# A mixture-of-experts block: down projection in three fp32r passes, with low parts written over the weights

## The diff under test

The down projection is computed in the same three fp32r passes as gate and up. High parts have eight places instead of four, in the two buffers that held high and low chunks; low parts are written in place over the weights in the ring, through a second name for the same memory. VectorE subtracts two chunks in one instruction. The hidden rows get a low part as well. The four subtractions of expert 0 that Pool made are VectorE's. All slots are free only when TensorE has used them. VectorE takes the results of an expert from PSUM one expert later than before, and its token numbering is at other places of its program.

```diff
+        ring_at = -(-nc.sbuf_base // 32) * 32
         ring = sb("ring", [P, 6, PIECE])
+        ring_low = nc.alloc_sbuf_tensor_at("ring_low", [P, 6, PIECE], F32R, offset=ring_at)
...
-        high = sb("high", [P, KD * T + D], F32R)
-        low = sb("low", [P, KD * T + D], F32R)
-        work = sb("work", [P, 3 * F])
+        high = sb("high", [P, KD * T + D + F], F32R)
+        low = sb("low", [P, KD * T + D + F], F32R)
+        work = sb("work", [P, 2 * F])
...
-        wchunk = [part[:, 0:KD * T].rearrange("p (b n) -> p b n", b=4) for part in (high, low)]
-        xselT = [part[:, KD * T:].rearrange("p (k j) -> p k j", k=KD) for part in (high, low)]
+        wsplit = [part[:, KD * T:KD * T + D].rearrange("p (b k m) -> p b k m", b=2, k=4) for part in (high, low)]
+        chunk_high = [part[:, i * D:(i + 1) * D] for part in (high, low) for i in range(4)]
+        pair_high = [part[:, i * 2 * D:(i + 1) * 2 * D] for part in (high, low) for i in range(2)]
...
+        def first_piece(kind, e):
+
+            if kind == GU:
+                return 0 if isinstance(e, int) and e == 0 else 12 * e - 4
+            return 12 * e + 8 if isinstance(e, int) and e == E - 1 else 12 * e + 16
+
+        def first_phase(kind, e, odd):
+
+            if isinstance(e, int):
+                return first_piece(kind, e) % 8
+            return (0 if odd else 4) if kind == GU else (4 if odd else 0)
+
+        def slot_of(kind, e, odd, half=0):
+
+            if kind == DOWN:
+                return 5 if odd else 2
             if isinstance(e, int) and e == 0:
-                return (4, 5), [(slot_in[4], 16), (slot_in[5], 16)]
+                return 4 + half
+            return (0 if odd else 3) + half
...
             def refill(e, s):
-                sp.wait_ge(gu_low, 8 * e - 12)
+                sp.wait_ge(piece_pe, 12 * e - 24)
                 gate_up(e, 0, s)
-                sp.wait_ge(gu_low, 8 * e - 8)
+                sp.wait_ge(piece_pe, 12 * e - 20)
                 gate_up(e, 1, s + 1)
-                sp.wait_ge(y_pe, e - 2)
+                sp.wait_ge(piece_pe, 12 * e - 16)
                 down(e - 1, s + 2)
...
-            for k in range(4):
-                pool.wait_ge(gu_high, k + 1)
-                nc.gpsimd.tensor_tensor(wchunk[1][:, k], ring_k[4][:, k, :], as_f32(wchunk[0][:, k]),
-                                        ALU.subtract).then_inc(gu_low, 1)
...
+            def split(kind, e, odd, pieces):
+
+                for k in pieces:
                     if k % 4 == 0:
-                        act.wait_ge(*waits[k // 4])
-
-                    if not (isinstance(e, int) and e == 0 and k < 4):
-                        act.wait_ge(chunk_pe, 8 * e + k - 3)
-                    nc.scalar.activation(wchunk[0][:, k % 4], ring_k[slots[k // 4]][:, k % 4, :],
-                                         ACT.Copy).then_inc(gu_high, 1)
+                        act.wait_ge(*landed(kind, e, odd, k // 4))
+                    first = first_piece(kind, e)
+                    if not (isinstance(first, int) and first + k < 8):
+                        act.wait_ge(piece_pe, first + k - 7)
+                    to = chunk_high[(first_phase(kind, e, odd) + k) % 8]
+                    nc.scalar.activation(to, ring_k[slot_of(kind, e, odd, k // 4)][:, k % 4, :],
+                                         ACT.Copy).then_inc(piece_high, 1)
...
+            def expert(e, odd):
+
+                split(GU, e, odd, range(6, KD))
+                if not (isinstance(e, int) and e == 0):
+                    split(DOWN, e - 1, not odd, range(KF))
+                split(GU, e + 1, not odd, range(2))
                 silu(e)
-                if not last:
-                    sel_copy(e + 1)
-                    split(e + 1, range(4), *gate_up_place(e + 1, not odd))
+                sel_copy(e + 1)
+                split(GU, e + 1, not odd, range(2, 6))
                 hid_copy(e)
...
+            def split_low(kind, e, odd, pairs):
+
+                for i in pairs:
+                    first = first_piece(kind, e)
+                    dve.wait_ge(piece_high, first + 2 * i + 2)
+                    k, slot = 2 * i % 4, slot_of(kind, e, odd, i // 2)
+                    at = (first_phase(kind, e, odd) + 2 * i) % 8 // 2
+                    two = lambda ap: ap.rearrange("p k n -> p (k n)")
+                    V.tensor_tensor(two(low_k[slot][:, k:k + 2, :]), two(ring_k[slot][:, k:k + 2, :]),
+                                    as_f32(pair_high[at]), ALU.subtract).then_inc(pair_low, 1)
...
+            def hidden_low(e):
+                dve.wait_ge(hidT_ok, e + 1)
+                V.tensor_tensor(hidT[1].rearrange("p k j -> p (k j)"), bank[4][:],
+                                as_f32(hidT[0].rearrange("p k j -> p (k j)")), ALU.subtract).then_inc(hidT_low, 1)
+
+            def expert(e, odd, stored_rows=None):
+                if not (isinstance(e, int) and e == 0):
+                    hidden_low(e - 1)
+                if not (isinstance(e, int) and e < 2):
+                    rows(e - 2, 1 if odd else 0, stored_rows)
+                split_low(GU, e, odd, range(2, 4))
+                if not (isinstance(e, int) and e == 0):
+                    split_low(DOWN, e - 1, not odd, range(2))
+                hidden(e)
+                split_low(GU, e + 1, not odd, range(1))
+                tokens_low(e + 1)
+                split_low(GU, e + 1, not odd, range(1, 2))
...
+            def piece(kind, e, odd, k, left, to, halves=(0, 1)):
+
+                hi = chunk_high[(first_phase(kind, e, odd) + k) % 8]
+                lo = low_k[slot_of(kind, e, odd, k // 4)][:, k % 4, :]
+                for q, (a, w) in enumerate(((0, hi), (0, lo), (1, hi))):
+                    for h in halves:
+                        last = mm(bank[to + h][:], left[a][:, k, :], w[:, h * HALF:(h + 1) * HALF],
+                                  start=k == 0 and q == 0, stop=k == (KD if kind == GU else KF) - 1 and q == 2)
+                return last
+
+            def gate_up(e, odd):
 
                 for k in range(KD):
                     if k % 4 == 0:
                         pe.wait_ge(sel_low, 2 * e + k // 4 + 1)
-                    pe.wait_ge(gu_low, 8 * e + k + 1)
-                    for q, (a, w) in enumerate(((0, 0), (0, 1), (1, 0))):
-                        for h in range(2):
-                            last = mm(bank[h][:], xselT[a][:, k, :], wchunk[w][:, k % 4, h * F:(h + 1) * F],
-                                      start=k == 0 and q == 0, stop=k == KD - 1 and q == 2)
-                    last.then_inc(chunk_pe, 1)
-
-            def down(slot, halves=(0, 1)):
-                for h in halves:
+                    if k % 2 == 0:
+                        pe.wait_ge(pair_low, (0 if isinstance(e, int) and e == 0 else 6 * e - 2) + k // 2 + 1)
+                    piece(GU, e, odd, k, xselT, 0).then_inc(piece_pe, 1)
...
-            def down_rows(e, slot, value):
-                pe.wait_ge(slot_in[slot], value)
-                pe.wait_ge(hidT_ok, e + 1)
-                down(slot).then_inc(y_pe, 1)
+            def down_rows(e, odd):
+                pe.wait_ge(hidT_low, e + 1)
+                for k in range(KF):
+                    if k % 2 == 0:
+                        pe.wait_ge(pair_low, 6 * e + 8 + k // 2 + 1)
+                    piece(DOWN, e, odd, k, hidT, 2).then_inc(piece_pe, 1)
```

More of the change, by code:

```diff
@@ L111, in hybrid_block @@
         silu_g, hid = work[:, 0:F], work[:, F:2 * F]
-        hidT = work[:, 2 * F:3 * F].rearrange("p (k j) -> p k j", k=KF)
+        hidT = [part[:, KD * T + D:].rearrange("p (k j) -> p k j", k=KF) for part in (high, low)]
+        over_hidT = yflat[:, 2 * D:2 * D + F].rearrange("p (k j) -> p k j", k=KF)
+        squares = yT[:, :, 0:P]
         pool_w_sb = work[:, 0:NG * P].rearrange("p (g d) -> p g d", g=NG)
         h2 = [mixbuf[:, 0:D], mixbuf[:, D:2 * D], work[:, 0:D], mixbuf[:, 0:D]]
-        gated = work[:, D:D + HALF]
         scoreT = yflat[0:E, 0:T]
@@ L118, in hybrid_block @@
         hT = [part[:, 0:KD * T].rearrange("p (k t) -> p k t", k=KD) for part in (high, low)]
-        wsplit = [part[:, KD * T:].rearrange("p (b k m) -> p b k m", b=2, k=4) for part in (high, low)]
-        wchunk = [part[:, 0:KD * T].rearrange("p (b n) -> p b n", b=4) for part in (high, low)]
-        xselT = [part[:, KD * T:].rearrange("p (k j) -> p k j", k=KD) for part in (high, low)]
+        wsplit = [part[:, KD * T:KD * T + D].rearrange("p (b k m) -> p b k m", b=2, k=4) for part in (high, low)]
+        chunk_high = [part[:, i * D:(i + 1) * D] for part in (high, low) for i in range(4)]
+        pair_high = [part[:, i * 2 * D:(i + 1) * 2 * D] for part in (high, low) for i in range(2)]
+        xselT = [part[:, KD * T:KD * T + D].rearrange("p (k j) -> p k j", k=KD) for part in (high, low)]
         as_f32 = lambda ap: ap.bitcast(F32)
         ring_k = [ring[:, s, :].rearrange("p (k n) -> p k n", k=4) for s in range(6)]
```

(156 more changed lines are left out.)

8 lines of the change are left out of this document (3 added, 5 removed).

## The program it belongs to

```python
h = modulate(rmsnorm(x, norm1_g), sh1, sc1)          # x: 512 tokens x 1024, float32
proj = h @ w_in                                       # 1024 -> 2048
y_mix = concat(short_gated_conv(...), multiscale_pool(...))
x = x + g1 * (y_mix @ w_out)
h2 = modulate(rmsnorm(x, norm2_g), sh2, sc2)
combine = route(h2, w_router, router_bias)            # 16 experts, two for each token
for e in range(16):
    g, u = split(h2 @ w_gate_up[e])                   # 1024 -> 2 x 512
    y = (silu(g) * u) @ w_down[e]                     # 512 -> 1024
    out = out + combine[:, e] * y
x = rmsnorm(x + g2 * out, final_g)
```

## Baseline

| what | value |
|---|---|
| median of 3 runs | 587.85 us (587.0 to 588.67) |
| span of the profiled execution | 585.9 us |
| TensorE matmul busy | 489.2 us, 83% |
| VectorE busy | 410.2 us, 70% |
| ScalarE busy | 252.6 us, 43% |
| Pool busy | 128.5 us, 22% |
| data moved | 167.36 MB, mean 286 GB/s |

### Profiler output for the unedited kernel

One profiled execution on the slowest core, in us unless ns is written; L12 is line 12 of the kernel. 1 busy time (PEld: TensorE's weight loads), 2 busy tenths in 40 slices (PEclk: granted clock), 3 DMA queues, 4 the chain that ended last, 5 costly groups with the idle time before them and its releaser, 6 DMA issues.

```text
span 585.9 us, 6140 instructions
## 1 busy us (share of the span) xinstructions
PE 489.2 (83%) x2123; PEld 354.5 (61%) x2123; DVE 410.2 (70%) x497; ACT 252.6 (43%) x341; POOL 128.5 (22%) x125
## 2 busy tenths in 40 slices
PE   0447999999899861689999999999999999999800
PEld 0345777777677641576766676667766776667300
DVE  0777579997797988577675657665776567665446
ACT  3534333232444460265464545555564546463102
POOL 3022445665444233100001000101010101000150
PEclk9957999999999995689999999999999999999965
DMA  8999523756937250658899999999999999945184
GB/s 274 411 391 393 206 106 144 287 190 242 400 142 271 118 214 2 252 184 318 311 355 365 397 371 367 397 401 378 373 380 410 379 371 367 375 163 180 51 316 171
DMA packets 47507, 167.36 MB, mean 286 GB/s; under 512 B 3552, under 2 KB 4096, under 8 KB 47488
## 3 DMA queue, kind: packets, MB, share of 16 engines
q1 hardware_dynamic: 39104, 143.15, 65.1%
q0 software_dynamic: 6384, 22.57, 10.0%
q10 hardware_dynamic: 2000, 1.38, 0.8%
HBM read 154.52 MB, written 12.58 MB: 285 GB/s over the span
## 4 chain that ended last, share of the span: by engine, by line
PE 73%; DVE 14%; DMA 3%; issue 3%; ACT 3%; POOL 2%; SPq 0%; POOLq 0%; DVEq 0%; ACTq 0%
PE bank L1280 31%; PE bank L1287 19%; PE bank L1192 11%; PE bank L1234 5%; DVE acc L709 4%; PE bank L1268 3%; DVE work L872 2%; DMA x_sb<-in_x_dram 2%; POOL low L390 2%; DVE low L803 1%; PE bank L1294 1%; PE bank L1217 1%; DMA ring<-y_rows,slot_main 1%; PE bank L1179 1%; DVE ring L1129 1%
## 5 line engine op out<-in xcount | busy, mean ns | idle before, releaser
L797 DVE TENSOR_TENSOR low<-ring,high 128x1024 fp32r<-128x1024 f32 x124 | 147.6, 1222 | 34.2 <-ACT high L575 26.4
L575 ACT ACTIVATE high<-ring 128x1024 fp32r<-128x1024 f32 x128 | 130.4, 1059 | 31.2 <-PE bank L1280 31.2
L1287 PE MATMUL bank<-ring,work 128*128 128x512 f32 x256 | 112.6, 593 | 1.0 <-DVE acc L1010 1.0
L1280 PE MATMUL bank<-high 128*128 128x512 f32 x256 | 81.7, 401 | 3.8 <-DVE low L797 2.2
L1287 PEld LDWEIGHTS bank<-ring,work 128*128 128x128 f32 x256 | 47.5, 190 | 54.9 <-issue 53.6
L1280 PE MATMUL bank<-low,high 128*128 128x512 f32 x256 | 80.6, 396 | 0.0
L1280 PE MATMUL bank<-high,low 128*128 128x512 f32 x256 | 80.4, 396 | 0.0
L709 DVE SCALAR_TENSOR_TENSOR acc<-ring,c_act,acc 128x1024 f32<-128x1024 f32 x48 | 73.9, 1540 | 4.0
L390 POOL TENSOR_TENSOR low<-ring,high 128x512 fp32r<-128x512 f32 x32 | 49.5, 1547 | 49.5 <-ACT high L498 49.5
L1192 PE MATMUL bank<-high 128*128 128x512 f32 x128 | 54.5, 426 | 4.3 <-DVE low L732 2.8
L1280 PEld LDWEIGHTS bank<-high 128*128 128x128 f32 x256 | 47.8, 192 | 13.5 <-issue 4.3
(11 more groups left out here) (166 smaller groups left out, 588.3 us busy)
## 6 DMA issues: line engine op xcount, KB each, us to landing
ring<-in_w_gate_up_dram SPq DMA_DIRECT2D x32, 2048.0 KB, 14.0
ring<-in_w_down_dram SPq DMA_DIRECT2D x16, 2048.0 KB, 10.6
ring<-in_w_ada_dram SPq DMA_DIRECT2D x8, 2048.0 KB, 10.8
ring<-in_w_ada_dram SPq DMA_DIRECT2D x8, 1024.0 KB, 18.1
ring<-in_w_in_dram SPq DMA_DIRECT2D x8, 1024.0 KB, 15.1
y_rows<-acc POOLq DMA_DIRECT2D x15, 512.0 KB, 8.5
ring<-in_w_out_dram SPq DMA_DIRECT2D x2, 2048.0 KB, 7.7
x_sb<-in_x_dram SPq DMA_DIRECT2D x4, 512.0 KB, 9.6
```

The source lines that it names most:

```text
L575: nc.scalar.activation(wchunk[0][:, k % 4], ring_k[slots[k // 4]][:, k % 4, :], ACT.Copy).then_inc(gu_high, 1)
L797: V.tensor_tensor(wchunk[1][:, k % 4], ring_k[slots[k // 4]][:, k % 4, :], as_f32(wchunk[0][:, k % 4]), ALU.subtract).then_inc(gu_low, 1)
L1280: last = mm(bank[h][:], xselT[a][:, k, :], wchunk[w][:, k % 4, h * F:(h + 1) * F], start=k == 0 and q == 0, stop=k == KD - 1 and q == 2)
L1287: last = mm(bank[2 + h][:], hidT[:, k, :], ring_k[slot][:, k, h * HALF:(h + 1) * HALF], start=k == 0, stop=k == KF - 1)
```

## A guess before measuring

TensorE was taken to set the pace in the expert stage, with transfers the second limit. 22.7 us gained over 16 experts, less 3.5 and 3, gave 16 us, so 572 us, range 566 to 581.

## Measured

The edit saved 4.1% of the run time.

The changed kernel takes 563.08 us (median of 4 runs, 563.07 to 564.24); the kernel before, on the same chip, 587.66 us. The ratio is 0.9587, with a 95% interval of 0.9574 to 0.9601: 24.6 us less, where 16 were forecast.

What follows compares the result with a forecast made beforehand.

Steps and rivals of the forecast that it cites:

- The period of an expert: Expert stage: 24 fp32r down matmuls take 5.4 us against 6.9, so 1.4 us less and a period near 17.7.
- The added work of VectorE: Per expert: six chunk pairs 13.1 us plus 3.9 of small operations, 17.0 of the 17.7 us; fits, barely.
- The pass of chunks from Pool to VectorE costs little: Ahead of expert 0: the chunks passed to VectorE fall in the wait for a gather and cost little.
- The loads: Transfers, second limit: 17.7 us needs 417 GB/s, best stretch 410; loads far ahead absorb most, 2 to 3 us lost.
- The first experts: First three or four experts: VectorE also numbers tokens, so its work will not fit; 3 to 4 us taken off.
- The last expert: Counted among the 16 experts that gain 1.4 us each, 22.7 us together, all of it on the path.
- 22.7 - 3.5 - 3 = 16 us: Whole kernel: gain over 16 experts, less the first experts' loss and the transfers' loss, giving 572 us.
- The two deductions: Taken off the 22.7 us: 3 to 4 us for the first experts, 2 to 3 us for the transfers.

Runs made afterwards that it cites:

- a kernel with so little work that only the loads hold it: Changed kernel without the middle pass (high x low weights) of gate, up and down, VectorE's chunk subtractions cut to 32 columns; 534.36 us (one run).

## Looking back

### Why the forecast had the direction right and the size wrong

The measured gain, 24.6 us, has two causes. The main one is the down projection in three fp32r passes: put back to fp32 alone, with every other part of the changed kernel kept, the time rises from 563.1 to 582.7 us, and an expert takes 19.10 us instead of 17.69. So these passes are worth 19.6 us. The other cause was missed: taking four subtractions from Pool frees VectorE during the routing. With four subtractions of no use put back on Pool, the changed kernel takes 571.8 us, 8.7 more; with Pool's four moved to VectorE alone, the kernel before takes 582.4 us, 5.6 less than its 588.0. The rest of the change takes part of this back, so that all of it but the passes is worth some 5 us.

**The period of an expert: right.** TensorE was said to set the pace, and the period to go to 17.7 us. It is 17.69, with TensorE busy in all of it. The sixteen fp32 matmuls of an expert had a recorded 7.03 us; 24 fp32r matmuls at 0.227 us are 5.4.

**The added work of VectorE: right in sum.** 17.0 us were forecast, and VectorE is busy 16.97 us per expert. That it meets so closely is partly luck: the six pairs of chunks take 13.7 us instead of 13.1, and the small operations 3.3 instead of 3.9. It fits into the 17.69 without a wait of TensorE, and so do ScalarE's 14.0 us.

**"The pass of chunks from Pool to VectorE costs little": the step that failed.** It was weighed as 4.6 us of added VectorE work in the wait for the gather. What it takes away was not asked. In the kernel before, six VectorE operations on 128x32 and 128x16 elements took 9.54 us from 215.00, beside four Pool subtractions that took 9.27 from 215.04; after, they take 1.27. They stand on the chain from scores to mask to token numbers to gather to expert 0, so the mask comes 8.5 us earlier. The added work itself is not free either: from mask to the first matmul of expert 0 it now takes 13.95 us instead of 12.15, because VectorE comes later to the low part of the gathered rows. Behind that 0.9 us come back, as the first matmuls run at a granted clock of 0.50 for 2.7 us instead of 4.4. So the kernel leads by 7.56 us at the transposes of expert 0; with Pool's subtractions of no use put back it is 1.2 us behind the kernel before at that point. The 9.54 us for six tiny operations stood in the trace of the kernel before.

The Trainium skill, in "SBUF — State Buffer", section "SBUF: two separate sides", says that GpSimd and VectorE share one pair of ports, and that a VectorE operation with two SBUF inputs and a GpSimd operation that reads SBUF hold it one after the other, for a whole instruction: the loser fully blocks. By that rule, the trace agrees: 9.54 us beside 9.27, and 9.75 beside 9.38 with Pool's useless work.

**The loads: 2 to 3 us taken off, none seen lost.** The deficit was sized from a need of 417 GB/s and a best stretch of 410. Over eight experts the kernel before moved 58.67 MB, so a period of 17.69 us needs 415 GB/s; and a kernel with so little work that only the loads hold it runs at 412 GB/s, 17.80 us per expert. So the changed kernel lies 0.11 us below what the loads can keep up. Over 13 experts that makes 1.4 us, and TensorE never waits for it. In line with this, the median time from issue to landing of a gate or up load rises from 10.2 us in the stretch from 255 to 300 us to 12.1 us from 450 to 490. The mechanism (loads far ahead absorb the deficit) was right, the deficit was mis-sized. A further cut of TensorE's time per expert would meet the loads at once.

The Trainium skill, in "Perfetto Trace Analysis", section "Roofline", says that a single core can pull more than its share of the memory rate but is bounded by its 16 DMA engines, at about 435 GB/s in aggregate. This case's highest steady rate is 412 GB/s, 5% below it, and the measured figure is the one that decides here.

**The first experts: 3 to 4 us taken off, 1.7 lost.** Experts 1 and 2, where VectorE also numbers tokens, gain 0.61 and 0.53 us instead of 1.41; from expert 3 on the full gain is there. With the down projection put back to fp32, the same two experts take 0.82 and 0.88 us more than in the kernel before, so the three passes save their 1.41 us there too, and it is the rest of the change that costs.

**The last expert: counted as a gain of 1.4 us, it lost 2.2.** The last down projection has nothing to overlap with. It now waits for the low part of the hidden rows, behind two pairs of chunks and the results of expert 14 on VectorE:

```profile
517.51 4.50 DVE L833 TENSOR_TENSOR ring_low<-ring,low 128x2048 fp32r<-128x2048 f32 x2 [1.20 <-ACT low L601]
...
521.92 1.28 DVE L1049 TENSOR_TENSOR acc<-bank,gate_bc 128x512 f32<-128x512 f32 x2
523.12 0.68 DVE L1085 TENSOR_TENSOR low<-bank,high 128x512 fp32r<-128x512 f32 x1
```

TensorE stands still for 3.07 us, where it had waited 1.01. After that idle time it ran at a granted clock of 0.50, the 1.2 GHz level, from 523.90 to 527.00 us, where the kernel before stayed at 1.00 after its shorter wait. So the last down projection took 7.3 us (523.90 to 531.19), as long as the fp32 one with 7.1. The lead falls from 27.0 to 24.8 us.

Summed up: forecast 22.7 - 3.5 - 3 = 16 us. Measured in the trace: 7.6 from the routing, 0.6 + 0.5 + 13 x 1.41 = 19.5 from fifteen experts, less 2.2 at the end, 24.8 us. The missing term was the routing's, 7.6 us. The two deductions were also too large by 4.8 us together, and the end too good by 3.6, so these errors cancelled in part.

### What to carry to other kernels

Before costing work that moves from Pool to VectorE, look at what VectorE did at the moments when Pool worked: small operations with means of microseconds are the sign, and moving the work can pay although VectorE gets more of it. A DMA rate of a kernel that another engine paces is not the limit of its loads; compare with the best sustained stretch, and ask how far ahead the loads are. Cost the first and the last round of a loop by themselves, since there the waits that overlap hides elsewhere are open.

### What was not expected of the hardware

- A VectorE operation of 128x32 or 128x16 elements beside a Pool subtraction of 128x1024 lasted as long as that: Pool's four took 2.3 us each, and four of VectorE's six had 2.2 to 2.3 us (9.54 us for the six), against 0.2 us alone. This held for Pool work on other tiles too (9.75 us for the six).
- A DMA busy share of 1.00 or 1.01 did not mean full: the same queues show it at 384 GB/s in the kernel before, and 1.03 at 412 in the kernel that the loads hold.
- Loads, gathers and stores together gave 412 GB/s for 142 us on end, between 407 and 420 in slices of 3.6 us, while the same bytes requested at a period of 19.10 us swung between 296 and 424 GB/s in slices of 3.8 us.
- After an idle time of 3.07 us ahead of the last down projection TensorE's granted clock was 0.50 for the next 3.1 us; in the run with Pool's idle subtractions, after the same 3.07 us, it was 0.63. After idle times of 1.01 us (the kernel before) and 1.66 us (the changed kernel with fp32 down) it stayed at 1.00. The last down projection took 7.3 us, where 24 matmuls at 0.227 us would be 5.4.
